# Attention and last norm: transposes behind the next step's output matmuls, and a half part's sum of squares by matmuls alone

### Which function is being tuned?

```python
def rms_norm(x, g):
    x32 = x.astype(jnp.float32)
    y = x32 * lax.rsqrt(jnp.mean(x32 * x32, axis=-1, keepdims=True) + EPS)
    return (y * g.astype(jnp.float32)).astype(x.dtype)

def block_attention(q, k, v):
    ...
    def one_block(qi):
        s = jnp.einsum('bqkgd,bskd->bkgqs', qi.astype(jnp.float32), k32) * scale
        p = jax.nn.softmax(s, axis=-1)
        return jnp.einsum('bkgqs,bskd->bqkgd', p, v32).astype(q.dtype)
...
    y_prompt = rms_norm(xp, final_norm_g)
    y_sample = rms_norm(xs, final_norm_g)
```

### Which lines change?

The transposes of a soon item stand 1.5 steps behind instead of 1: behind the next step's PV instead of ahead of it. And in the norms the sum of the first six chunks is no longer made on GpSimd for the first half part of the last norm; TensorE sums all eight chunks there, as it did already for the second half part.

```diff
@@ -251,7 +251,7 @@
             banks[qc // 2] = it["acc", qc // 2]
             if i == nk - 1 and qc % 2 == 1:
                 ends.append(qc // 2)
-                late.append((now + (1 if it["soon"] else 2), it, qc // 2))
+                late.append((now + (1.5 if it["soon"] else 2), it, qc // 2))
         add("PV", p, banks, tuple(ends))
 
@@ -317,6 +317,7 @@
         due(i)
         place(2)
         part(i - ahead, i)
+        due(i + 0.5)
         place(1)
@@ -752,7 +753,7 @@
     def summed(norm, part):
 
-        return norm != (0, 0) and part != (2, 256, 256)
+        return norm != (0, 0) and part in (0, 1, 2)
```

### What did one profiled run look like?

The page is one execution under the profiler, slowest core; times in us unless marked ns, Lnnn a source line. Parts: engine busy times, 40 slices in busy tenths (PEclk is TensorE's granted clock), DMA queues, the critical chain, the costliest instruction groups (busy, mean ns, idle before and its releaser), DMA issues.

```text
span 1302.7 us, 22041 instructions; the slowest of 8 cores (1299.6 to 1302.7 us)
## 1 busy us (share of the span) xinstructions
PE 1209.4 (93%) x7510; PEld 634.2 (49%) x7510; DVE 739.2 (57%) x1257; ACT 545.0 (42%) x829; POOL 228.8 (18%) x308
## 2 busy tenths in 40 slices
PE   1678899999999999999999999999999999999996
PEld 0234466654444444444456666665444444444444
DVE  3266333347566557655675546374675566655657
ACT  1467888847411221122564645454662211122133
POOL 3145100014000000000324232323420000000022
PEclk9989999999999999999999999999999999999998
DMA  9951744410774446566221423324237233231104
GB/s 177 226 102 33 116 80 67 74 26 12 153 117 78 66 66 102 94 98 98 33 33 19 97 41 74 68 47 78 53 66 120 47 61 49 49 65 33 33 16 179
DMA packets 20700, 99.19 MB, mean 76 GB/s; under 512 B 3184, under 2 KB 6256, under 8 KB 10992
## 3 DMA queue, kind: packets, MB, share of 16 engines
q0 software_dynamic: 11696, 75.01, 35.7%
q1 hardware_dynamic: 8896, 22.77, 5.3%
HBM read 161.24 MB, written 11.53 MB: 133 GB/s over the span
## 4 chain that ended last, share of the span: by engine, by line
PE 82%; DVE 5%; DMA 4%; ACT 4%; issue 3%; POOL 0%; DVEq 0%; ACTq 0%; SPq 0%; POOLq 0%
PE ps L970 26%; PE ps L982 20%; PE ps L943 11%; PE ps L996 6%; PE ps L906 4%; PE ps L883 3%; DMA xT<-xin 2%; PE ps L1010 2%; PE ps L1022 2%; DMA wsl<-wqkv 2%; PE ps L834 2%; DVE xT L1362 2%; ACT arena L1115 1%; DVE arena L1354 1%; ACT hT L1115 1%
## 5 line engine op out<-in xcount | busy, mean ns | idle before, releaser
L1115 ACT ACTIVATE arena<-ps 128x512 f32<-128x512 f32 (+1 forms) x328 | 248.9, 772 | 475.0 <-PE ps L970 431.1
L970 PE MATMUL ps<-hT,wsl 128*128 128x512 bf16 x1536 | 337.7, 379 | 0.0
L1362 DVE SCALAR_TENSOR_TENSOR xT<-ps,modT,xT 128x512 f32<-128x512 f32 (+1 forms) x392 | 284.1, 737 | 83.1 <-PE ps L943 53.0
L982 PE MATMUL ps<-arena,wsl 128*128 128x512 bf16 x1152 | 256.7, 378 | 0.0
L1354 DVE TENSOR_TENSOR arena<-arena 128x512 bf16<-128x512 f32 x192 | 131.8, 692 | 194.1 <-ACT arena L1115 194.1
L970 PEld LDWEIGHTS ps<-hT,wsl 128*128 128x128 bf16 x1536 | 148.2, 98 | 178.5
L982 PEld LDWEIGHTS ps<-arena,wsl 128*128 128x128 bf16 x1152 | 106.7, 97 | 126.9
L943 PE MATMUL ps<-arena,wsl 128*128 128x512 bf16 (+1 forms) x640 | 129.3, 361 | 0.0
L789 PE MATMUL ps<-scT,wsl 128*128 128x2 bf16 x640 | 104.3, 165 | 0.0
L1679 POOL DMA_DIRECT2D wsl<-w x32 | 17.1, 533 | 437.3 <-PE ps L970 173.9
L943 PEld LDWEIGHTS ps<-arena,wsl 128*128 128x128 bf16 x640 | 63.1, 99 | 61.5 <-issue 1.2
(11 more groups left out here) (132 smaller groups left out, 1194.4 us busy)
## 6 DMA issues: line engine op xcount, KB each, us to landing
wsl<-w POOLq DMA_DIRECT2D x32, 1024.0 KB, 10.4
wsl<-w_mod POOLq DMA_DIRECT2D x24, 1024.0 KB, 12.0
wsl<-wr POOLq DMA_DIRECT2D x8, 1024.0 KB, 11.2
xT<-xin SPq DMA_DIRECT2D x3, 2048.0 KB, 18.4
yT<-xT SPq DMA_DIRECT2D x8, 512.0 KB, 2.9
wsl<-wqkv POOLq DMA_DIRECT2D x3, 1024.0 KB, 24.9
ns<-rsr SPq DMA_DIRECT2D x11, 256.0 KB, 4.1
wsl<-wo POOLq DMA_DIRECT2D x2, 1024.0 KB, 10.5
```

What stands on the lines that cost most here:

```text
L970: ins = mm(ps[:, bk, :], w8(("w1", l, g))[:, kc, oc * 128:(oc + 1) * 128], hT[:, kc, tsl(t)], start=kc == 0, stop=kc == 7)
L982: ins = mm(ps[:, bk, :], w4(("w2", l, g))[:, kc, oc * 128:(oc + 1) * 128], h1[:, G["units", l, g, t], kc, :], start=kc == 0, stop=kc == 3)
L1115: return nc.scalar.activation(out=out, in_=in_, func=func, **kw)
L1362: return nc.vector.scalar_tensor_tensor(out=out, in0=in0, scalar=scalar, in1=in1, op0=op0, op1=op1)
```

### What were the times without the change?

| what | value |
|---|---|
| time, median of 3 | 1303.32 us (1302.8 to 1303.5) |
| the profiled execution | 1303.79 us, its span 1302.7 us |
| TensorE busy | 1209.4 us (93%) |
| VectorE busy | 739.2 us (57%) |
| ScalarE busy | 545.0 us (42%) |
| GpSimd busy | 228.8 us (18%) |
| transposes, L920 | 96, from 164.9 to 279.6 us; idle before them 10.2 us in 19 places until VectorE's scaling (L1354) |
| output matmuls, L906 | 832, from 159.2 to 276.0 us |
| ScalarE in the window 210 to 230 us | busy 18.21 of 20 us |

### What happened to the run time?

New time over old: 0.9982, so close to no change.

| | time, median | range of the undisturbed runs |
|---|---|---|
| before, beside it | 1303.48 us | 1302.5 to 1304.5 |
| after | 1301.08 us | 1300.2 to 1302.0 |

The ratio is 0.9982, 95% interval 0.9975 to 0.9989: 2.35 us less (1.4 to 3.3). Runs in which one die ran at a lower clock (1383 us and above) are left out of the ratio.

What follows compares the result with a forecast made beforehand. TensorE, closely followed by ScalarE's exponentials, was taken to bound attention; VectorE's residual adds and ScalarE's squares the kernel's end. Transposes 0.8 us plus last norm 0.1 us gave 0.9 us less: 1302.4 us, range 1299.0 to 1304.8.

Steps and rivals of the forecast that it cites:

- the last norm brings 0.1 us: Last norm, first half part: TensorE's last sums follow ScalarE's last squares anyway, statistic ready about the same time; 0.1 us gained.
- one of two ways to 1296 us: Either the new attention stop is short and both old ones go, or TensorE's clock holds through the last norm: 1296 us.
- GpSimd's adds: Last norm, first half part: these adds vanish and five TensorE matmuls of 256 columns are added; no separate size given.
- the attention nets 0.1 us per short item: Attention, per short item: 0.59 + 0.51 us saved, about 1.0 given back; 0.8 us for eight, less where exponentials set the pace.
- The first half's move: Attention: a whole output step now precedes these transposes, so their 0.59 us stop per short item should go.
- The second half's move: Attention: the 0.51 us stop before these transposes is replaced by one of 0.9 to 1.1 us elsewhere.
- the second stop changes its place: Next long item's first output matmul waits for the bank VectorE's copy frees after both scalings: 0.9 to 1.1 us, not 0.51.
- the exponentials set the pace: Attention: TensorE outruns them, gains nothing at the first stop, each new stop costs 0.6 us more: 1308 us; slower, chance 0.12.

### Why was the prediction right in its time and wrong in its parts?

**The main cause.** The kernel became 2.35 us faster (ratio 0.9982, interval 0.9975 to 0.9989): 1301.08 us against 1303.48. The prediction was 1302.4 us, 0.9 us less than before, in a range of 1299.0 to 1304.8; so the time fell inside a range of 5.8 us while the gain was more than twice the forecast one. By the traces 1.7 us of it are in the last norm and 0.8 us in the attention. The largest single part is TensorE's clock. Before, TensorE idled 2.32 us for GpSimd's last add, the granted clock fell to about half (0.59 and 0.56 in two windows of 2 us; the 1.2 GHz level for most of them), and the last 48 matmuls of the MLP behind it took 6.84 us instead of 5.40, with VectorE waiting 2.05 us for the first of them instead of 1.14. With eight sums in place of three, TensorE works inside that wait (six sums, then 1.45 us idle) and keeps 2.4 GHz. Shown by a kernel with the old adds and the old wait, in which 15 discarded matmuls stand inside the wait: the 48 matmuls took 5.40 us on all eight cores, and 1.2 us of the 1.7 us were gained, as the mean of the eight cores. The other 0.5 us came with the end of GpSimd's adds (below). The Trainium skill, "TensorE: Matmul & The Clock Gate", section "What's actually happening", describes a clock that is passed at half rate unless recent activity releases it; the traces agree, with 0.59 behind the idle stretch and 1.00 where it was filled.

**Forecast: the last norm brings 0.1 us, since TensorE's last two sums follow ScalarE's last squares anyway.** This is the step that failed: it brought 1.7 us, 17 times as much. Its argument was half true: the last sum follows the last square in both kernels (idle 1.45 us until ScalarE after the change). It looked only at when the statistic is ready and not at what TensorE does next and at which clock, though the trace of the kernel before shows it: granted clock 0.59 and 0.56 behind the wait, and 16 of the matmuls there took 3.16 us in the chain that ended last, 0.20 us each (after the change 48 took 5.40 us, 0.11 us each). The prediction named a clock that holds only as one of two ways to 1296 us and did not price it by itself: it was worth 1.2 us.

**GpSimd's adds were counted as off the path.** They were not quite. Beside them one pair of VectorE's 512-column scalings took 1.83 us, without them 1.41, in every trace of either kind, and from the start of this pair to the first of the 48 matmuls it was 8.6 us with them and 8.1 without. With TensorE making all eight sums but the adds left running unread, the whole time showed no gain: 1305.16 us against 1304.93 before. The adds cost 0.5 us, and on five cores of eight the clock fell again, for another 1.2 us. The Trainium skill, "SBUF — State Buffer", section "Who interferes with whom", says that a VectorE instruction with two inputs from SBUF and a GpSimd instruction that reads SBUF lock each other out, the later one waiting; the scaling has two such inputs, and the trace agrees in direction: the pair that took 1.83 us lost 0.42 us beside an add of 0.71, and the later adds, which began 0.79 us into a pair, took 1.13 to 1.16 us while the pair lost nothing.

**Forecast: the attention nets 0.1 us per short item, 0.8 us in all.** Right in sum (0.8 forecast, 0.8 measured): first to last transpose 114.7 us before, 113.8 to 114.0 after. That was partly luck, for its two terms were both too large and their errors cancelled. The first half's move was to save its whole stop, 0.59 us; in the place looked at it saved 0.38 us (from scores to scores 1.76 us before, 1.38 after), because the scaling is still not ready when the moved transposes come: they start 0.75 us after the eight output matmuls begin, where an unhindered follower starts 0.45 us after. The second half's move was to cost 0.5 us more than it saved; it cost 0.32 us more (from the last scores before the short item to the next long item's first output matmul 2.32 us before, 2.64 after). These are the differences of single places. The whole stretch gives, for each of eight short items, 0.45 us saved by the first half's move (a kernel with this move alone is 3.6 us shorter there) and 0.34 us lost by the second's (with both moves 2.8 us of them are gone again): 0.1 us net, 0.8 us in all.

**Forecast: the second stop changes its place, since VectorE scales both halves of the short item before its copy frees the bank.** Confirmed in its place, a little shorter than forecast. The stop stands before the next long item's first output matmul, 0.77 to 0.87 us in seven of the eight places of one core and 1.18 in the eighth, released by VectorE's copy; the forecast was 0.9 to 1.1. With only the first half moved, that stop vanished and the stretch fell to 111.1 to 111.6 us, so moving the second half gives back 2.8 of 3.6 us.

**Forecast as the way to slower: the exponentials set the pace.** They did not at this size of gain: the same kernel with only the first half moved shows another 2.8 us saved with the same exponentials.

### What carries over to other kernels?

Where a wait like the one of 2.3 us here stands ahead of the last matmuls of a kernel, look at the granted clock behind it before pricing the wait: extra matmuls placed inside it can pay (1.2 us here) though nothing becomes ready sooner. When transposes are moved behind later work, follow the accumulator bank as well as the data: on an engine that works in order, the copy that frees the bank falls behind everything that now stands before it, and the right distance can differ between the two halves of one item. And for a change of 1 us, compare stretches inside the traces of all cores; here the whole time varied more.

### What was not expected of the hardware?

- The clock holds or falls by a small margin. With TensorE idle 1.45 us between the sixth and the seventh sum it held on all eight cores, in the changed kernel and in the one with the last norm's half alone; with 0.41 and 1.47 us idle around the sixth sum it held on three cores and fell on five of the same run (the kernel with the adds left running unread). What decides it between these cores stays open.
- A GpSimd add of 256 columns took 0.71 us where it began 0.57 us into VectorE's pair of scalings and 1.13 to 1.16 us where it began 0.79 us into one; in the first case the pair lost 0.42 us, in the others nothing (1.40 to 1.42). In these traces the delay falls on one engine or the other, not on both.
